# Reordering the expert stage of a two-layer diffusion backbone: tiles 0 and 1 first, half of tile 2 between them, the rest gathered beside the streamed v table

## The chip, the cores and the metric

The kernel runs on one core of a Trainium2 chip. The metric is device time in microseconds. Before the change the median of three runs is 3574.1 us (3565.07 to 3582.12). The profiled execution took 3584.9 us, and its trace spans 3583.1 us.

## The reference, cut to what matters

512 latent tokens of 1024 channels go through two layers. Each layer has a token mixer (neighbourhood attention in layer 0, a Fourier mixing in layer 1) and then a PEER expert stage, whose only lines that matter here are these:

```python
q = (xt @ w_query).reshape(t, PEER_HEADS, 2, PEER_HALF)            # 8 heads, two halves of 128
s = jnp.einsum('thpk,pek->thpe', q, sub_keys)                      # 128 scores per half
s_a, i_a = lax.top_k(s[:, :, 0], 16);  s_b, i_b = lax.top_k(s[:, :, 1], 16)
cand_s = s_a[..., :, None] + s_b[..., None, :]                     # 256 candidates
top_s, pos = lax.top_k(cand_s.reshape(...), 16)                    # 16 experts per head
g = softmax(top_s)
act = gelu(einsum('thkd,td->thk', u_tab[idx], xt))                 # 128 rows of u per token
return einsum('thk,thkd->td', g * act, v_tab[idx])                 # 128 rows of v per token
```

Both tables have 16384 rows of 1024 floats (64 MB each), and each layer has its own pair.

## The kernel before, in words

The tokens are four tiles of 128. In the expert stage every tile needs, for each of its 8 heads and each of the 16 chosen experts, one row of u per token: an indirect DMA of 128 rows of 4 KB (512 KB), issued by GpSimd (POOL, `gather`, line 581). VectorE takes the dot product of that row with the token (`dot`, line 1434). That makes 512 u gathers and 512 dots a layer. An *item* is one (tile, head) with its 16 dots, and `ORDER` lists the 32 items of a layer; a *slot* is one dot of an item, n*16+k.

The v side is done in two ways. Tiles 0 and 1 are *dense*: ScalarE, VectorE and TensorE turn indices and gates into one-hot matrices and spread them into a weight matrix per tile (`spread_0` and `keep_0` for tile 0, `spread_1` and `keep_1` for tile 1, 32 groups each), and then the whole v table is streamed by SyncE in 128 pieces of 512 KB (`value_table`, line 508) and multiplied by TensorE (line 1008). Tiles 2 and 3 are *gathered*: 128 v rows each by indirect DMA. Tile 2's rows are added by TensorE through a diagonal matrix (`add_row` of TensorE, line 937), tile 3's by VectorE in PSUM (`add_row` of VectorE, line 1551).

The order before: 24 items of tiles 0, 2 and 1 in a fixed pattern, then the 8 items of tile 3. N1 is 24. The v gathers of tile 2 stand between the u gathers, at every second slot after each of its items (`V_AT`). The groups of tile 1 (`W1_AT`) stand at slots N1*16+4 and the 31 following ones, and the v table starts when the last of these is done (`w1_ps` in line 505). From item N1+1 on, each u gather from k=4 on is followed by a v gather of the item before, and the last 4 v gathers of that item close the turn.

All order is written out in program order on each engine; there is no scheduler. The buffers are slots too: 6 rows for u and 3 for v in the first 24 items, then 3 for u, 3 for v, and 3 (later 5) for the table. A gather into a row waits until the work that read that row before is done (`u_free`, `v_pe`, `v_dve`), and on POOL everything stands in one queue. The top-k work of an item (`halves`, lines 1446 to 1461, and `choose`, lines 1470 to 1486; together a *pick*) is done on VectorE two items ahead. Scores for two heads of a tile come from a *chunk* (lines 811 to 829 on TensorE, 1125 to 1135 on ScalarE).

## Time and profile before

| What | Value |
|---|---|
| median of three runs | 3574.1 us |
| profiled execution, its own time | 3584.9 us |
| span of its trace | 3583.1 us |
| PE busy | 73% |
| VectorE (DVE) busy | 69% |
| POOL busy | 52% |
| ScalarE (ACT) busy | 27% |
| mean rate of DMA | 291 GB/s |

Busy shares are averages over the whole span. DMA-issuing is what POOL does here, and its records cover only the time in which it prepares a gather. A DMA row's waits and landings are given apart. PE being busy does not mean that it works at its peak: in the expert stage before the table it runs at a granted clock well under full.

### The profile page before, as it was taken

What the parts mean: (1) busy time and instruction counts of PE and PEld (TensorE: products, weight loads), DVE (VectorE), ACT (ScalarE), POOL (GpSimd) and SP (SyncE); (2) the same over time, 40 slices, a digit from 0 to 9 for tenths busy, and PEclk for the clock granted to TensorE, in tenths of its full rate; (3) what the DMA queues carried; (4) which work ended last, traced back from release to release, by engine and by line L of the source; (5) the groups of instructions that cost most, each with busy time, mean ns of one, the idle gap of its engine ahead of it and who ended that gap; (6) DMA issues with size and microseconds to landing.
All of it is one profiled execution on the core that took longest, in us unless ns stands there. A gap on an engine that the chain in (4) does not pass through costs nothing.

```text
span 3583.1 us, 27058 instructions
## 1 busy us (share of the span) xinstructions
PE 2630.2 (73%) x7540; PEld 1332.6 (37%) x7540; DVE 2464.1 (69%) x5309; ACT 957.2 (27%) x2169; POOL 1867.2 (52%) x1659
## 2 busy tenths in 40 slices
PE   8999997565565465499999885666554465599996
PEld 3546773222222223444443432222222224344442
DVE  3563437787888878966655438788778878866655
ACT  2003331011136575700000211111156657400000
POOL 0001214777777775544443016777777784544442
PEclk9999999788777787599999998898877786699998
DMA  8671025999999997799999147999999997899997
GB/s 298 235 257 71 1 75 177 330 324 324 339 334 340 337 351 271 236 378 386 380 389 382 67 139 250 325 337 343 328 320 335 335 336 241 287 378 373 376 393 279
DMA packets 295942, 1044.13 MB, mean 291 GB/s; under 512 B 30336, under 2 KB 30720, under 8 KB 295424
## 3 DMA queue, kind: packets, MB, share of 16 engines
q0 software_dynamic: 231744, 847.35, 65.6%
q1 hardware_dynamic: 64064, 195.21, 14.4%
q8 instruction: 57, 0.93, 0.1%
...
HBM read 1040.34 MB, written 2.10 MB: 291 GB/s over the span
## 4 chain that ended last, share of the span: by engine, by line
DMA 29%; PE 22%; POOL 21%; DVE 17%; issue 9%; ACT 1%; SPq 0%; DVEq 0%; ACTq 0%; POOLq 0%
POOL r L581 15%; DMA r<-peer_v,idx 11%; DMA modb<-peer_v,idx 11%; POOL modb L581 6%; DMA r<-peer_u,idx 5%; PE ps L937 3%; DVE r L1434 3%; DVE ps L1551 3%; PE ps L789 3%; DMA modb<-peer_u,idx 2%; PE ps L721 2%; PE ps L731 2%; PE ps L811 2%; PE ps L872 2%; PE ps L739 2%
## 5 line engine op out<-in xcount | busy, mean ns | idle before, releaser
L581 POOL DMA_INDIRECT r<-peer_u,idx x768 | 883.4, 1150 | 689.2 <-DVE r L1434 316.0
L1434 DVE CUSTOM_DVE_ANT_0 r<-r 128x1024 f32<-128x1024 f32 x768 | 925.6, 1223 | 356.7 <-DMA r<-peer_u,idx 351.9
L937 PE MATMUL ps<-r 128*128 128x512 f32 x680 | 421.1, 753 | 366.7 <-DMA r<-peer_v,idx 316.2
L581 POOL DMA_INDIRECT r<-peer_v,idx x340 | 395.8, 1164 | 285.5 <-DVE ps L1551 213.8
L1008 PE MATMUL ps<-r 128*128 128x512 f32 x1152 | 507.8, 596 | 13.0 <-DMA r<-peer_v 13.0
L1008 PE MATMUL ps<-modb,r 128*128 128x512 f32 x896 | 398.6, 597 | 17.4 <-DMA modb<-peer_v 17.3
L581 POOL DMA_INDIRECT modb<-peer_u,idx x256 | 315.7, 1233 | 128.4 <-issue 76.2
L1434 DVE CUSTOM_DVE_ANT_0 modb<-modb,r 128x1024 f32<-128x1024 f32 x256 | 308.2, 1223 | 85.1 <-DMA modb<-peer_u,idx 82.5
L937 PEld LDWEIGHTS ps<-r 128*128 128x128 f32 x680 | 138.4, 225 | 589.0 <-issue 465.3
L937 PE MATMUL ps<-modb,r 128*128 128x512 f32 x344 | 200.3, 712 | 210.5 <-ACT r L1157 112.9
L1008 PEld LDWEIGHTS ps<-r 128*128 128x128 f32 x1152 | 219.5, 191 | 292.8 <-issue 274.1
L1551 DVE SCALAR_TENSOR_TENSOR ps<-r,ps 128x1024 f32<-128x1024 f32 x168 | 216.4, 1288 | 144.7 <-DMA r<-peer_v,idx 135.2
L581 POOL DMA_INDIRECT modb<-peer_v,idx x172 | 202.5, 1177 | 144.9 <-DVE ps L1551 104.8
L1150 ACT ACTIVATE r<-r 128x16 f32<-128x16 f32 x32 | 6.9, 216 | 973.3 <-DVE r L1434 973.3
L1008 PEld LDWEIGHTS ps<-modb,r 128*128 128x128 f32 x896 | 170.4, 191 | 236.3 <-issue 224.0
L811 PE MATMUL ps<-r 128*128 128x512 f32 x512 | 235.7, 615 | 3.7 <-issue 2.4
L937 PEld LDWEIGHTS ps<-modb,r 128*128 128x128 f32 x344 | 67.6, 218 | 321.9 <-issue 185.4
L947 PE MATMUL ps<-r 128*128 128x128 f32 x512 | 89.0, 331 | 118.6 <-ACT r L1188 118.6
L1551 DVE SCALAR_TENSOR_TENSOR ps<-modb,r,ps 128x1024 f32<-128x1024 f32 x86 | 110.8, 1288 | 79.8 <-DMA modb<-peer_v,idx 77.7
L1183 ACT ACTIVATE r<-iota,r 128x128 f32<-128x128 f32 x512 | 155.6, 387 | 0.0
L957 PE MATMUL ps<-modb 128*128 128x128 f32 x352 | 86.2, 422 | 87.2 <-DVE modb L1534 77.1
L811 PEld LDWEIGHTS ps<-r 128*128 128x128 f32 x512 | 100.8, 200 | 127.9 <-issue 127.9
...
## 6 DMA issues: line engine op xcount, KB each, us to landing
...
r<-peer_u,idx POOLq DMA_INDIRECT x768, 6.1
...
```

The lines of the kernel that those rows point to most:

```text
L581: pool.indirect_dma_start(out=dst, out_offset=None, in_=table, in_offset=bass.IndirectOffsetOnAxis(ap=idx[:, t, col:col + 1], axis=0)).the ...
L721: ins = pe.matmul(dst[:, 0:width], w[:, k, blk * P:(blk + 1) * P], src[:, k, :], start=(k == 0), stop=(k == KD - 1))
L731: ins = pe.matmul(dst, lhs, w[:, k, :], start=(k == 0), stop=(k == KD - 1))
L789: ins = pe.matmul(ps[:, OUT_BANK[L][t] + half, :], lhs(k), w_out(half, k), start=(k == 0), stop=(k == KD - 1))
L811: ins = pe.matmul(ps[:, 2, :], hxT[t][:, k, :], wq[:, c4, k, :], start=(k == 0), stop=(k == KD - 1))
L937: ins = pe.matmul(ps[:, half, :], diag[:, z % 4, :], v_row[z % VS][:, half * BIG:(half + 1) * BIG], start=(z == 0), stop=(z == HK - 1), sk ...
L947: ins = pe.matmul(ps[:, 5 + g % 2, q * P:(q + 1) * P], ab0[g % 2][:, 1, q, :], ab0[g % 2][:, 0, q, :], start=True, stop=True)
L957: ins = pe.matmul(ps[:, 2 + g % 2, q * P:(q + 1) * P], ab1[g % 3][:, 1, q, :], ab1[g % 3][:, 0, q, :], start=True, stop=True)
L1008: ins = pe.matmul(ps[:, 4 + 2 * i + half, :], w_sp[i][:, a, :], d_row[D_SLOT[a]][:, half * BIG:(half + 1) * BIG], start=(a == 0), stop=(a ...
L1183: ins = act.activation(ab[:, s, q, :], iota128[:], ACT.Abs, scale=-1.0, bias=tr[0][:, s, 4 * g + q:4 * g + q + 1])
L1434: dve.tensor_tensor_reduce(u_row[c], u_row[c], hx[t], 1.0, 0.0, ALU.mult, ALU.add, out).then_inc(u_free, 1)
L1551: dve.scalar_tensor_tensor(acc, v_row[c], gate, acc, ALU.mult, ALU.add).then_inc(v_dve, 1)
```

## The change

It reorders the items and moves half of tile 2 behind the others.

- `ORDER` has first 20 items, the 16 of tiles 0 and 1 with heads 0 to 3 of tile 2 between them; then heads 4 to 7 of tile 2 and the 8 heads of tile 3. N1 becomes 20, and N3 = 24 is the first item of tile 3.
- Heads 4 to 7 of tile 2 are now added by VectorE, so that TensorE adds 64 rows a layer (NPE) and VectorE 192 (NDVE).
- The v gathers of tile 2's first three heads stand at every third slot, those of the fourth at every second.
- Chunks come earlier, two per item in some items. Tile 0's groups stand at every fourth slot from item 11 (before: every fifth from item 14).
- Items 18 and 19 each make two picks; items 20 and 21 make none (`PICK_AT`).
- A copy of tile 2's normed rows is put into a row of the table's ring (`hx2_late`), and the third piece of the table waits until the dots of item 23 are done.
- From item 27 on u has 4 rows and v has 4 (before: 3 and 3). Tile 1's one-hots have 2 buffers (before 3).
- The spread matmuls now write PSUM with a step of four floats, and the copies to the weight matrix read and write (key, token) in that order.
- Tiles 0, 1 and 2 are finished before the last row sums of tile 3 end (before: three of the four tiles after it). `dft_pos` of layer 1 is loaded after the last gathered row, not at piece 100 of the table.

```diff
-ORDER = [(0, 0), (2, 0), (0, 1), (0, 2), (2, 1), (0, 3), (0, 4), (2, 2), (0, 5), (0, 6), (2, 3), (0, 7),
+ORDER = [(0, 0), (0, 1), (2, 0), (0, 2), (0, 3), (0, 4), (0, 5), (2, 1), (0, 6), (0, 7),
...
-ORDER = ORDER + [(3, h) for h in range(PH)]
+ORDER = ORDER + [(2, h) for h in range(4, PH)] + [(3, h) for h in range(PH)]
...
+N3 = ITEM[3, 0]
+NPE = 4 * TOPK
+NDVE = (NITEM - N1) * TOPK
+PICK_AT = {N1 - 2: [N1, N1 + 1], N1 - 1: [N1 + 2, N1 + 3], N1: [], N1 + 1: []}
+N4 = 27
...
-        _at = (ITEM[2, _i] + 1) * TOPK + 5 + 2 * _m
+        _at = (ITEM[2, _i] + 1) * TOPK + 5 + (3 if _i < 3 else 2) * _m
...
-    _at = 14 * TOPK + 1 + 5 * _g
+    _at = 11 * TOPK + 1 + 4 * _g
...
-        c = s % 6 if s < N1 * TOPK else (s - N1 * TOPK) % 3
+        if s < N1 * TOPK:
+            c = s % 6
+        elif s < N4 * TOPK:
+            c = (s - N1 * TOPK) % 3
+        else:
+            c = (0, 1, 2, 6)[s % 4]
...
+    for z in range(NPE + NDVE):
+        c = z % 3 if z < NPE + (N4 - 1 - N1) * TOPK else z % 4
...
+                    if a == 2:
+                        sp.wait_ge(u_free, NROW * L + N3 * TOPK)
...
+            sp.wait_ge(v_dve, NDVE)
+            sp.dma_start(dft_pos_sb, dft_pos.rearrange("(k p) n -> p k n", p=P)).then_inc(wf_in[1], 16)
...
+                    if s == N4 * TOPK:
+                        pool.wait_ge(d_free, NKEY * L + 16)
...
-                        ins = pe.matmul(ps[:, 2 + g % 2, q * P:(q + 1) * P], ab1[g % 3][:, 1, q, :], ab1[g % 3][:, 0, q, :],
+                        ins = pe.matmul(ps[:, 2 + g % 2, :].rearrange("p (a q) -> p q a", q=4)[:, q, :],
+                                        ab1[g % 2][:, 1, q, :], ab1[g % 2][:, 0, q, :],
...
-                    act.activation(w_sp[1][:, :, 4 * g:4 * g + 4].rearrange("p a q -> p q a"),
-                                   ps[:, 2 + g % 2, :].rearrange("p (q a) -> p q a", q=4), ACT.Copy).then_inc(w1_ok, 1)
+                    act.activation(w_sp[1][:, :, 4 * g:4 * g + 4],
+                                   ps[:, 2 + g % 2, :].rearrange("p (a q) -> p a q", q=4), ACT.Copy).then_inc(w1_ok, 1)
...
+                        if (n, k) == (19, 15):
+                            act.wait_ge(u_free, NROW * L + max(s for s in range(N1 * TOPK) if U_SLOT[s] == 3) + 1)
+                            act.activation(hx2_late, hx[2], ACT.Copy).then_inc(hx2_ok, 1)
...
+                        if len(picks) == 2 and k in (3, 11):
+                            ct = halves(picks[k // 8])
+                        if len(picks) == 2 and k == 7:
+                            choose(picks[0], ct)
...
+                    if z == 4 * TOPK:
+                        dve.wait_ge(v_dve, NDVE * L + z)
+                        finish(0, 2, acc)
...
+                        if n == NITEM and k == 3:
+                            dve.wait_ge(d_free, NKEY * (L + 1))
+                            for i in range(2):
+                                finish(1 + i, i, ps[:, 4 + 2 * i:6 + 2 * i, :].rearrange("p a n -> p (a n)"))
...
-                dve.wait_ge(v_dve, HK * L + HK)
-                finish(1, 3, acc)
-                dve.wait_ge(d_free, NKEY * L + NKEY)
-                for i in range(2):
-                    finish(2 + i, i, ps[:, 4 + 2 * i:6 + 2 * i, :].rearrange("p a n -> p (a n)"))
+                dve.wait_ge(v_dve, NDVE * (L + 1))
+                finish(3, 3, acc)
```

The POOL queue where the first v gathers of layer 0 stand (peer_u and peer_v are the tables; x_ok0 and v_pe are semaphores). Before:

```order
L581 DMA modb<-peer_v,idx 128x1024 [waits x_ok0]
L581 DMA r<-peer_u,idx 128x1024 [waits u_free] x2
L581 DMA r<-peer_v,idx 128x1024
L581 DMA modb<-peer_u,idx 128x1024 [waits u_free] x2
L581 DMA r<-peer_v,idx 128x1024
L581 DMA r<-peer_u,idx 128x1024 [waits u_free] x2
L581 DMA modb<-peer_v,idx 128x1024 [waits v_pe]
```

and after:

```order
L610 DMA modb<-peer_v,idx 128x1024 [waits x_ok0]
L610 DMA r<-peer_u,idx 128x1024 [waits u_free] x3
L610 DMA r<-peer_v,idx 128x1024
L610 DMA r<-peer_u,idx 128x1024 [waits u_free]
L610 DMA modb<-peer_u,idx 128x1024 [waits u_free] x2
L610 DMA r<-peer_v,idx 128x1024
L610 DMA r<-peer_u,idx 128x1024 [waits u_free] x3
L610 DMA modb<-peer_v,idx 128x1024 [waits v_pe]
```

One v gather per three u gathers stands where one per two stood.

The SyncE queue at the start of layer 1's v table (w1_ps counts tile 1's spread groups, d_free the pieces used up). Before:

```order
L508 DMA modb<-peer_v 128x1024 [waits w1_ps]
L508 DMA modb<-peer_v 128x1024
L508 DMA r<-peer_v 128x1024
L508 DMA modb<-peer_v 128x1024 [waits d_free] x2
L508 DMA r<-peer_v 128x1024 [waits d_free]
```

and after:

```order
L536 DMA modb<-peer_v 128x1024 [waits w1_ps]
L536 DMA modb<-peer_v 128x1024
L536 DMA r<-peer_v 128x1024 [waits u_free]
L536 DMA modb<-peer_v 128x1024 [waits d_free] x2
L536 DMA r<-peer_v 128x1024 [waits d_free]
```

The third piece has a wait that it did not have, and every later piece stands behind it.

The end of layer 1's expert stage on VectorE (ps<-modb,r,ps and ps<-r,ps are row sums of v; ps<-ps,modb and xres<-xres,ps finish a tile). Before:

```order
L1551 SCALAR_TENSOR_TENSOR ps<-modb,r,ps 128x1024
L1555 TENSOR_TENSOR ps<-ps,modb 128x1024
L1557 TENSOR_TENSOR xres<-xres,ps 128x1024
L1555 TENSOR_TENSOR ps<-ps,modb 128x1024
L1557 TENSOR_TENSOR xres<-xres,ps 128x1024
L1555 TENSOR_TENSOR ps<-ps,modb 128x1024
L1557 TENSOR_TENSOR xres<-xres,ps 128x1024
L1300 TENSOR_SCALAR ss<-ss 128x4
```

and after:

```order
L1599 SCALAR_TENSOR_TENSOR ps<-r,ps 128x1024 x3
L1603 TENSOR_TENSOR ps<-ps,modb 128x1024
L1605 TENSOR_TENSOR xres<-xres,ps 128x1024
L1339 TENSOR_SCALAR ss<-ss 128x4
```

Two of the three tiles finished there have moved ahead of the last 16 row sums.

## Rows read from the trace of the kernel before

**Rows 1.** The page, costliest groups: the dots and the row sums on VectorE.

```profile
L1434 DVE CUSTOM_DVE_ANT_0 r<-r 128x1024 f32<-128x1024 f32 x768 | 925.6, 1223 | 356.7 <-DMA r<-peer_u,idx 351.9
L1551 DVE SCALAR_TENSOR_TENSOR ps<-r,ps 128x1024 f32<-128x1024 f32 x168 | 216.4, 1288 | 144.7 <-DMA r<-peer_v,idx 135.2
```

**Rows 2.** Windows by stage: span, busy of PE, PEld, DVE, ACT, POOL, clock, DMA, GB/s.

```profile
568.20:1388.00 819.80, 479.51 (x1202) 217.78 (x1201) 663.95 (x1652) 281.95 (x679) 622.60 (x510) 0.82 0.91 327
1388.00:1504.70 116.70, 61.79 (x232) 50.66 (x230) 104.49 (x266) 85.86 (x184) 57.27 (x49) 0.53 0.68 221
1504.70:1989.00 484.30, 454.02 (x1056) 201.79 (x1056) 299.37 (x472) 27.62 (x46) 207.57 (x205) 0.97 0.97 372
2139.70:2970.50 830.80, 475.97 (x1203) 216.58 (x1202) 663.48 (x1653) 281.91 (x679) 634.26 (x510) 0.82 0.91 322
...
3085.60:3564.60 479.00, 449.75 (x1056) 200.45 (x1056) 298.50 (x472) 27.63 (x46) 210.43 (x205) 0.97 0.96 366
```

**Rows 3.** Windows of items 9, 10, 11, 24, 25 of layer 0.

```profile
882.40:919.00 36.60, 23.63 (x35) 7.87 (x36) 27.62 (x69) 2.01 (x5) 28.73 (x25) 0.76 0.98 364
919.00:949.20 30.20, 18.05 (x50) 8.07 (x48) 26.87 (x67) 5.83 (x11) 23.63 (x18) 0.87 0.89 301
949.20:983.50 34.30, 18.45 (x37) 7.41 (x38) 27.33 (x70) 3.65 (x10) 26.34 (x22) 0.72 0.93 341
1388.00:1436.20 48.20, 27.69 (x101) 21.43 (x100) 39.53 (x116) 32.44 (x71) 16.49 (x17) 0.57 0.59 185
1436.20:1504.70 68.50, 34.10 (x133) 29.24 (x132) 64.96 (x151) 53.41 (x114) 40.78 (x32) 0.50 0.74 246
```

**Rows 4.** Timeline of item 10, VectorE and POOL: start, us, what, idle before.

```profile
921.24 1.22 DVE L1434 CUSTOM_DVE_ANT_0 r<-r 128x1024 f32<-128x1024 f32 x1
...
921.29 1.98 POOL L581 DMA_INDIRECT modb<-peer_u,idx  x1 [0.30 <-issue]
...
923.58 0.94 POOL L581 DMA_INDIRECT modb<-peer_u,idx  x1 [0.30 <-issue]
```

**Rows 5.** Line 1446 in item 0 of layer 0: what it waited for.

```profile
  ACT r L1135: 7.5, 1
```

**Rows 6.** Timeline of item 24: a group of tile 1 on PE and ScalarE.

```profile
1416.07 2.07 PE L957 MATMUL ps<-modb 128*128 128x128 f32 x8 [0.32 <-DVE modb L1534]
1416.65 1.23 ACT L1206 ACTIVATE r<-iota,r 128x128 f32<-128x128 f32 x4
...
1418.54 1.05 ACT L1213 ACTIVATE r<-ps 128x512 f32<-128x512 f32 x1
1419.39 1.24 ACT L1206 ACTIVATE modb<-iota,r 128x128 f32<-128x128 f32 x4
```

**Rows 7.** Windows of item 27, item 30 and the last row sums of layer 0.

```profile
1578.50:1656.20 77.70, 77.04 (x179) 33.67 (x179) 48.23 (x86) 4.22 (x7) 31.45 (x32) 1.00 0.97 376
...
1804.20:1874.10 69.90, 69.90 (x164) 30.95 (x163) 40.39 (x51) 3.18 (x5) 32.20 (x32) 1.00 1.00 389
1933.80:1988.00 54.20, 50.67 (x119) 22.10 (x117) 28.57 (x26) 0.21 (x1) 17.21 (x19) 1.00 0.89 316
```

**Rows 8.** Gathers to landing, us, in the stretches 700:1000, 1388:1436 and 1600:1900.

```profile
DMA to landing us min/median/max: 4.9/6.0/7.1
...
DMA to landing us min/median/max: 4.1/4.9/5.6
...
DMA to landing us min/median/max: 5.0/10.1/13.2
```

**Rows 9.** The table's multiplies in layer 0, and the chain from its end into layer 1.

```profile
L1008 PE MATMUL ps<-modb,r x448: 592/592/1193, 1524.7 to 1973.6; 128*128 128x512 f32 x150
...
1987.99 1.24 DVE ps L1555
...
1990.47 1.15 DVE ps L1555
...
2007.80 14.13 PE ps L674 x64
```

More of the change, by code:

```diff
@@ L60 @@
 V_AT = {}
-for _i in range(PH):
+for _i in range(4):
     for _m in range(TOPK):
-        _at = (ITEM[2, _i] + 1) * TOPK + 5 + 2 * _m
+        _at = (ITEM[2, _i] + 1) * TOPK + 5 + (3 if _i < 3 else 2) * _m
         V_AT[_at // TOPK, _at % TOPK] = _i * TOPK + _m
@@ L89, with value_slots @@
 U_SLOT, U_NTH, U_PREV, U_USES = slots()
-VS = 3
-V_USES = [len(range(c, 2 * HK, VS)) for c in range(VS)]
+def value_slots():
+    v_slot, v_nth, v_prev, used, last = [], [], [], [0] * 4, [None] * 4
+    for z in range(NPE + NDVE):
+        c = z % 3 if z < NPE + (N4 - 1 - N1) * TOPK else z % 4
+        v_slot.append(c)
+        v_nth.append(used[c])
+        v_prev.append(last[c])
+        used[c] += 1
+        last[c] = z
+    return v_slot, v_nth, v_prev, used
+V_SLOT, V_NTH, V_PREV, V_USES = value_slots()
 def dense_slots():
@@ L214, in build @@
         row = [modb[:, AF, :], modb[:, SHF, :], r3[:, 3072:4096]]
-        ab1 = [m.rearrange("p (s q n) -> p s q n", s=2, q=4) for m in row]
-        u_row = [r3[:, 1024 * i:1024 * (i + 1)] for i in range(4)] + row[0:2]
-        v_row = [modb[:, GM, :], r3[:, 4096:5120], r3[:, 5120:6144]]
-        d_row = row + [r1[:, 0:1024], r1[:, 1024:2048]]
+        ab1 = [m.rearrange("p (s q n) -> p s q n", s=2, q=4) for m in row[0:2]]
+        u_row = [r3[:, 1024 * i:1024 * (i + 1)] for i in range(4)] + row[0:2] + [r1[:, 1024:2048]]
+        v_row = [modb[:, GM, :], r3[:, 4096:5120], r3[:, 5120:6144], r2[:, 0:1024]]
+        d_row = row + [r1[:, 0:1024], r2[:, 1024:2048]]
+        hx2_late = row[2]
         w_sp = [r2[:, :].rearrange("p (a t) -> p a t", a=NKEY), r1[:, :].rearrange("p (a t) -> p a t", a=NKEY)]
@@ L306, in build @@
         atT_ok = sem("atT_ok")
-        u_in = [sem(f"u_in{i}") for i in range(6)]
-        v_in = [sem(f"v_in{i}") for i in range(VS)]
+        u_in = [sem(f"u_in{i}") for i in range(7)]
+        v_in = [sem(f"v_in{i}") for i in range(4)]
         d_in = [sem(f"d_in{i}") for i in range(5)]
@@ L332, in build @@
         hT_ok = sem("hT_ok")
-        hx3_ok = [sem(f"hx3_ok{L}") for L in range(DEPTH)]
+        hx3_ok = sem("hx3_ok")
+        hx2_ok = sem("hx2_ok")
         gd_sub = sem("gd_sub")
@@ L970, in _ @@
                 for n in range(N1 + 3):
-                    if n == 13:
+                    if n == 11:
                         pe.wait_ge(hT_ok, 2 * NT * L + 2 * NT)
@@ L989, in _ @@
                             add_row(V_AT[n, k])
[L990 to L995 removed]
+                        for i, tc in enumerate(CHUNK_AT.get(n, [])):
+                            if k == 1 + 8 * i:
+                                queries(*tc)
+                            if k == 4 + 8 * i:
+                                turn_queries(*tc)
+                            if k == 7 + 8 * i:
+                                key_scores(*tc)
                         if (n, k) in W0_AT:
@@ L1281, in _ @@
                         done_square(0, 2)
-                for i, t in ((1, 3), (2, 0), (3, 1)):
+                for i, t in ((1, 0), (2, 1), (3, 3)):
                     done_square(i, t)
@@ L1429, in dot @@
                     if s == N1 * TOPK:
-                        dve.wait_ge(hx3_ok[L], 1)
+                        dve.wait_ge(hx2_ok, L + 1)
+                    if s == N3 * TOPK:
+                        dve.wait_ge(hx3_ok, L + 1)
+                    against = hx2_late if t == 2 and n >= N1 else hx[t]
                     c = U_SLOT[s]
@@ L1619, in _ @@
                 for n in range(NITEM + 1):
-                    if n == 10:
+                    picks = PICK_AT.get(n, [n + AHEAD] if n + AHEAD < NITEM else [])
+                    if n == 8:
                         below_max(0)
```

137 lines of the change are left out of this document (66 added, 71 removed).

## The prediction

> **What bounds the kernel now.** I read the stages first, then single items, then what each item waits for.
>
> The expert stage of a layer has three parts [rows 2]. In the first (items 0 to 23, 819.8 us in layer 0, 830.8 in layer 1) gathers go alone. In the second (items 24 and 25, 116.7 us, and 115.1 between the two layer 1 windows) tile 1's one-hots are built and DMA is at its lowest, 221 GB/s. In the third (483.3 us to the last row sum at 1988.0, and 479.0) table and gathers share DMA, at 372 and 366 GB/s. The change moves work from the first part to the third. It moves no byte away, so only the pace of each part can change.
>
> The first part is paced by POOL, though the page gives POOL 52%. A gather takes 0.94 us when it is free and leaves 0.30 us to the next, but one that starts under a dot takes up to 1.98 [rows 4]. Adding 0.30 us per gather to POOL's busy time gives 36.2 of 36.6 us for the item with 25 gathers, 32.9 of 34.3 for 22 and 29.0 of 30.2 for 18, while VectorE works 27 us in each [rows 3]. The Trainium skill, SBUF — State Buffer, on the pair of ports that VectorE and GpSimd share, says that a VectorE operation with two SBUF inputs and a GpSimd operation that reads SBUF exclude each other; the dot has two such inputs, a row sum has its accumulator in PSUM. By that rule, the trace agrees: 1.98 us under a dot; and by it the row sums that move to VectorE here would block POOL no further.
>
> The third part is paced by DMA and by the rows that a gather may use. A gather lands after 10.1 us beside the table, after 6.0 in the first part and 4.9 in the thin second part [rows 8]. PE is busy for the whole item 27, but its matmuls end with the gathers only by chance of balance: the table takes from 1524.7 us to the end, about 459 us [rows 9].
>
> **The change part by part**, per layer.
>
> *First part, 20 items for 24.* The items 9 to 11 take 101.1 us, 33.7 each; 23 such items leave 44.7 of the 819.8 for item 0. In it VectorE waited 7.5 for the scores of tile 2's first chunk [rows 5]; item 1 now is tile 0's, whose scores are there, so 37.2. Items 1 to 17: a stretch of 16 v gathers at every third slot covers 46 slots; three of them are 8.6 items. They have 21.3 gathers. From rows 3 a gather costs 1.24 us and the blocking 5 to 7 us per item, so 32.5, and with POOL's rest of 0.5 to 1.4 us 33: 283.8. The other 8.4 stay at 30.3 (item 10): 254.5. The softmax work adds 1.6. Items 18 and 19 have a second pick each. Item 27 has one and item 30 none, 48.2 against 40.4 us of VectorE [rows 7], so a pick is 7.8. They take 38 and 39: 77. Sum 654.1 against the mean of 825.3: **-171.2**.
> Bounds: the 8.6 items between 31 and 34.3 (-17 to +11). The chunks and tile 0's groups that come earlier I cost at nothing: ScalarE is busy 282 of 820 us. If it does fall behind, the copy of tile 2's rows, queued behind them, holds the dots of item 20, by up to some 10 us; the second pick of item 19 (4.9 us of it after the last dot) covers that copy of about 1 us otherwise.
>
> *Second part, now items 20 and 21.* The picks are gone, 7.8 us each, and one finish of 2.5. Item 25 is full on VectorE (65.0 of 68.5), so item 21 is 57 to 58; take 57. Item 24 was ScalarE's: one group per 2.74 us [rows 6], 12 groups are 33 of its 48.2, and the rest is the wait before them. Its copy of 1.05 us writes runs of four instead of single numbers; it stays or falls to the 0.6 of a plain copy. I take 0.65, and 12 x 0.4 less: 44 us. The spread matmuls of 2.07 us now write with a step; between nothing and twice as long, I take nothing, as PE has 0.7 us free in each group. Two buffers for three cost nothing as long as PE keeps that. Sum 101 against 115.9: **-15**. Bounds: -20 to +34, the 49 us of the second rival less these 15.
>
> *Items 22 and 23, new: gathers without the table.* The first two pieces come, the third waits for the dots of item 23. Behind it in SyncE's queue stand all other pieces, and behind them only layer 1's weights; PE alone waits, and it has time, as the table needs less than what follows. VectorE has 40.4 + 7.8 us in each, and 4.2 of one-hots in item 22: floors 52.4 and 48.2. Three rows each for u and v, and the four row sums without dots that close each item, cost some us more (by how much no row shows); take 56 and 53: **109**. Bounds 101 to 124.
>
> *From item 24 on.* The table needs its 455 us (as before, with its slow start). Items 24 to 26 have the rows of before and a pick: 75 (item 27 took 77.7, item 30 without a pick 69.9). Items 27 to 29 have four rows each; DMA is at its full rate already in item 30 (389 GB/s, share 1.00), so I take 68: together 429. The first 21 us of item 30 are still beside the table, for 5 of its 16 pairs. Then a pair (u and v, dot and sum) goes alone. Its floors are 2.5 us on VectorE [rows 1], 2.48 on POOL plus about 0.35 of blocking, and 2.9 by DMA at 364 GB/s, the fastest gather-only row [rows 3]. I take 2.9: 11 pairs are 32, item 31 is 41 with its last four sums left over. The last 20 sums took 54.2 with three rows, 2.7 each [rows 7]: a landing of about 6, the sum, the next issue, over three. Over four that is 1.75 to 2.0, so 35. Sum 429 + 21 + 32 + 41 + 35 = **558**. In bytes that is 126 pieces and 266 gathers of 0.524 MB, 206 MB, at 369 GB/s. Bounds: 538 (383 GB/s throughout, the mean of items 27 and 30) and 600. POOL's new wait for piece 16 at item 27 is over by then, 225 us after the table's start.
> Parts three and four together, 667 against a mean of 481.2: **+185.8**.
>
> *The end.* Two finishes of 2.4 us move ahead [rows 9]: **-4.8**. The load of dft_pos now starts with the last sum, and layer 1's first DFT began 19.8 us after it (1988.0 to 2007.8), now about 15; 2 MB at the 372 GB/s of the third part are 5.6 us, so it is hidden.
>
> Sum: -171.2 - 15 + 185.8 - 4.8 = -5.2 a layer, -10 in all. The profiled execution took 3584.9, so 3574.5; the median of the runs lies 0.3% under it, and by the ratio of 0.9971 the new median is **3564**.
>
> A second rule speaks against the change. The spread group takes 2.07 us now [rows 6], with a contiguous output. The Trainium skill, Advanced Engine Details and Errata, PSUM Cachelines, says that any access pattern in PSUM that is not contiguous slows matmuls down much. No row here has such a pattern; what it would do is the second rival.
>
> **The rivals.**
>
> *Pairs alone are slower than 2.9 us.* Without the table, gathers go in 57 pairs a layer (32 in items 22 and 23, 25 in items 30 and 31), with three rows in the first 32. If the loop of landing, dot, sum and POOL's order sets them and not DMA, a pair takes 3.4: 0.5 x 57 = 28 us a layer, 3621 in all. For it: in item 24, gathers alone with three rows, DMA came to only 185 GB/s [rows 3]. Against it: VectorE was short there, and a landing of 4.9 to 6.0 us over three rows allows 2.7. The change turns slower than before from 3.0 us on, and measurably so from 3.15.
>
> *The stepped writes double the spread matmuls.* A group then takes 4.1 + 0.7 = 4.8 us, against 2.7 in item 20 and 3.6 in item 21: 12 x 2.1 + 16 x 1.2 + 4 x 1.2 = 49 us a layer, about 3662. That is the time by the rule above.
>
> *DMA is filled from item 20 on.* Eight rows for gathers beside five for the table keep DMA at the 383 GB/s of items 27 and 30 to the end, so that the last part is 538, and items 22 and 23 come to VectorE's floors: -28 a layer, 3508. For it: share 1.00 in item 30. Against it: once the table has ended, gathers alone have not passed 364 GB/s in any row.
>
> **How the numbers follow.** The forecast has 0.48, with 3535 to 3590 as its own range (first-part items and copies at their bounds). Filled DMA 0.22, slow pairs 0.22, slow matmuls 0.08. What a measurement of this kernel can tell from no change is 0.5%, 18 us: under 3556 is faster. That takes 0.20 of the forecast and the 0.22 of filled DMA. 0.25 of the forecast and 0.03 of slow pairs fall within; the rest, 0.30, is slower. The range that leaves out 2 in 10 is 3505 to 3620.
>
> **What would show it.** Item 20 should start about 654 us after item 0 (before, item 24 after 820); light items stay at 30, those with v at 33. Item 22 should start 101 us later, item 24 109 after that, and the last sum 558 after that. The spread group on PE should stay at 2.1 us and ScalarE's copy fall under 1.05. A pair without the table shows the first rival. I am wrong if the first part shrinks by less than 155 us, or if the table, started 109 us late, makes PE and not the gathers end last.

## The result, and the profile after

The changed kernel takes 3624.4 us (median of four runs, 3621.0 to 3633.5). The ratio to the kernel before is 1.0142, with a 95% interval of 1.0111 to 1.0174. It is slower by some 1.4%, where 3564 us was forecast and 3505 to 3620 was given as the range. The profiled execution has a span of 3631.7 us against 3583.1, that is 48.6 more.

The windows by stage answer to [rows 2]: columns are the stretch, its length, the busy time of PE, PEld, DVE, ACT and POOL, TensorE's granted clock, DMA's share and its GB/s. The changed kernel, layer 0, then layer 1. The parts are items 0 to 19, 20 and 21, 22, 23, and all from item 24 to the last row sum.

```profile
560.90:1218.50 657.60, 360.95 (x944) 177.05 (x942) 567.26 (x1448) 240.88 (x598) 495.56 (x382) 0.74 0.87 303
1218.50:1320.00 101.50, 58.28 (x233) 46.53 (x233) 86.99 (x196) 76.02 (x184) 56.59 (x50) 0.61 0.80 258
1320.00:1384.40 64.40, 15.89 (x48) 9.79 (x48) 51.74 (x100) 12.08 (x23) 37.86 (x32) 0.61 0.82 288
1384.40:1447.90 63.50, 11.26 (x20) 4.92 (x21) 47.71 (x85) 3.18 (x5) 36.73 (x32) 0.54 0.83 298
1447.90:2016.60 568.70, 426.20 (x990) 186.90 (x988) 397.14 (x629) 25.83 (x42) 285.97 (x269) 0.88 0.96 365
...
2163.40:2820.20 656.80, 362.63 (x944) 177.63 (x942) 567.52 (x1447) 240.75 (x598) 493.17 (x382) 0.74 0.87 304
2820.20:2921.70 101.50, 60.32 (x233) 48.23 (x233) 86.69 (x196) 75.90 (x184) 56.19 (x50) 0.57 0.79 260
2921.70:2986.80 65.10, 16.24 (x48) 10.05 (x48) 51.63 (x99) 12.08 (x23) 37.53 (x32) 0.60 0.81 282
2986.80:3051.10 64.30, 11.20 (x22) 4.94 (x23) 47.80 (x85) 3.18 (x5) 37.84 (x32) 0.56 0.84 298
3051.10:3618.00 566.90, 424.73 (x987) 186.63 (x985) 397.09 (x629) 25.82 (x42) 284.78 (x269) 0.88 0.95 362
```

| Term, us a layer | forecast | layer 0 | layer 1 |
|---|---|---|---|
| items 0 to 19 | 654.1 | 657.6 | 656.8 |
| items 20, 21 | 101 | 101.5 | 101.5 |
| items 22, 23 | 109 | 127.9 | 129.4 |
| from item 24 on | 558 | 568.7 | 566.9 |
| stage | 1422.1 | 1455.7 | 1454.6 |
| stage before | | 1419.7 | 1424.9 |

The stage grew by 36.0 and 29.7 us where 0 was forecast. The passage from layer 0's last sum to layer 1's first dot shrank from 151.7 to 146.8, and the end after layer 1's last sum from 18.5 to 13.7. Those are the 4.8 us of each end. Layer 0's stage began 7.4 us earlier, in a part that the change doesn't touch and whose end varies from run to run (560.6 to 569.4 us in the kernels that follow). 36.0 + 29.7 - 9.7 - 7.4 = 48.6, which is the whole difference of the spans.

So two of the four terms hold within 3.5 us, and the loss lies in items 22 and 23 and behind them. VectorE's timeline at the end of item 23 shows it: start, length, engine, line, operation, and in brackets how long the engine had been idle and what released it. L1476 is the dot, L1599 the row sum, and the lines from L1512 to L1528 the second half of a pick.

```profile
1428.04 1.23 DVE L1476 CUSTOM_DVE_ANT_0 r<-r 128x1024 f32<-128x1024 f32 x1
...
1429.28 1.29 DVE L1599 SCALAR_TENSOR_TENSOR ps<-r,ps 128x1024 f32<-128x1024 f32 x1
1431.36 1.29 DVE L1599 SCALAR_TENSOR_TENSOR ps<-modb,r,ps 128x1024 f32<-128x1024 f32 x1 [0.78 <-DMA modb<-peer_v,idx]
1436.79 1.29 DVE L1599 SCALAR_TENSOR_TENSOR ps<-r,ps 128x1024 f32<-128x1024 f32 x1 [4.15 <-DMA r<-peer_v,idx]
1439.63 1.29 DVE L1599 SCALAR_TENSOR_TENSOR ps<-r,ps 128x1024 f32<-128x1024 f32 x1 [1.55 <-DMA r<-peer_v,idx]
1441.77 1.29 DVE L1599 SCALAR_TENSOR_TENSOR ps<-modb,r,ps 128x1024 f32<-128x1024 f32 x1 [0.85 <-DMA modb<-peer_v,idx]
1442.96 0.42 DVE L1512 MAX8 r<-r 128x8 f32<-128x256 f32 x1
...
1447.97 1.23 DVE L1476 CUSTOM_DVE_ANT_0 r<-r 128x1024 f32<-128x1024 f32 x1
```

And POOL's in the same stretch:

```profile
1425.77 1.77 POOL L610 DMA_INDIRECT modb<-peer_v,idx  x1 [1.02 <-DVE ps L1599]
1428.34 1.73 POOL L610 DMA_INDIRECT r<-peer_v,idx  x1 [0.81 <-DVE ps L1599]
1430.84 0.93 POOL L610 DMA_INDIRECT r<-peer_v,idx  x1 [0.77 <-DVE ps L1599]
1432.91 0.93 POOL L610 DMA_INDIRECT modb<-peer_v,idx  x1 [1.14 <-DVE ps L1599]
...
1436.63 0.94 POOL L610 DMA_INDIRECT r<-peer_u,idx  x1 [0.30 <-issue]
1449.48 1.67 POOL L610 DMA_INDIRECT r<-peer_u,idx  x1 [11.91 <-DVE r L1476]
```

I call this place the turn of an item. Item 23's last dot starts at 1428.04 and item 24's first at 1447.97, 19.9 us later. Each row sum of the turn stands for a v row that POOL could only order once an earlier sum had given the row back, some 6 to 9 us before. The waits are 0.78 + 4.15 + 1.55 + 0.85 = 7.3 us. Then comes a pick of 4.9 us that frees no row, and POOL, its three u rows filled, has nothing to issue for 11.9 us. Another 3.8 us of waiting for u rows stand at the start of item 23, behind the turn of item 22. From the fifth dot of item 23 (1393.3 us) to its last, VectorE waited only 3.1 us for gathers: inside the item, VectorE is the pace.

### The profile page after: what moved, and what is told of

The parts are those of the page before. It is cut to its first block, busy times and chain, and to the rows that moved or that the text cites. A ratio compares the mean times of both kernels' runs of the same rounds, so it can differ in the third digit from the quotient of the medians.

```text
span 3631.7 us, 25909 instructions
## 1 busy us (share of the span) xinstructions
PE 2388.4 (66%) x7028; PEld 1241.5 (34%) x7028; DVE 2623.1 (72%) x5437; ACT 877.6 (24%) x2047; POOL 1899.8 (52%) x1659
## 4 chain that ended last, share of the span: by engine, by line
DMA 29%; DVE 22%; POOL 21%; PE 18%; issue 9%; ACT 1%; SPq 0%; DVEq 0%; ACTq 0%; POOLq 0%
POOL r L610 15%; DMA r<-peer_v,idx 15%; DMA r<-peer_u,idx 7%; POOL modb L610 6%; DVE r L1476 4%; DVE ps L1599 4%; DMA modb<-peer_v,idx 3%; PE ps L821 3%; DMA modb<-peer_u,idx 2%; PE ps L753 2%; PE ps L763 2%; PE ps L771 2%; PE ps L904 1%; DVE modb L1576 1%; DVE modb L1476 1%
## 5 line engine op out<-in xcount | busy, mean ns | idle before, releaser
L610 POOL DMA_INDIRECT r<-peer_u,idx x812 | 950.9, 1171 | 719.2 <-DVE r L1476 341.5
L1476 DVE CUSTOM_DVE_ANT_0 r<-r 128x1024 f32<-128x1024 f32 x812 | 977.7, 1223 | 294.7 <-DMA r<-peer_u,idx 290.8
L1043 PE MATMUL ps<-r 128*128 128x512 f32 x1152 | 508.9, 597 | 185.1 <-DMA r<-peer_v 185.1
L1599 DVE SCALAR_TENSOR_TENSOR ps<-r,ps 128x1024 f32<-128x1024 f32 x270 | 347.7, 1288 | 149.0 <-DMA r<-peer_v,idx 140.4
L1043 PE MATMUL ps<-modb,r 128*128 128x512 f32 x896 | 399.1, 598 | 15.5 <-DMA modb<-peer_v 15.3
L1043 PEld LDWEIGHTS ps<-r 128*128 128x128 f32 x1152 | 220.0, 192 | 465.4 <-issue 273.2
L970 PE MATMUL ps<-r 128*128 128x512 f32 x336 | 246.4, 875 | 195.4 <-DMA r<-peer_v,idx 151.9
L610 POOL DMA_INDIRECT modb<-peer_u,idx x212 | 279.7, 1319 | 121.4 <-issue 58.2
L1476 DVE CUSTOM_DVE_ANT_0 modb<-modb,r 128x1024 f32<-128x1024 f32 x212 | 254.9, 1223 | 54.7 <-DMA modb<-peer_u,idx 53.3
L1043 PEld LDWEIGHTS ps<-modb,r 128*128 128x128 f32 x896 | 170.8, 192 | 234.5 <-issue 222.9
L843 PE MATMUL ps<-r 128*128 128x512 f32 x512 | 234.8, 613 | 3.7 <-issue 2.4
L970 PE MATMUL ps<-modb,r 128*128 128x512 f32 x176 | 126.2, 857 | 109.5 <-DMA modb<-peer_v,idx 74.1
L1599 DVE SCALAR_TENSOR_TENSOR ps<-modb,r,ps 128x1024 f32<-128x1024 f32 x112 | 144.1, 1287 | 71.8 <-DMA modb<-peer_v,idx 49.5
L970 PEld LDWEIGHTS ps<-r 128*128 128x128 f32 x336 | 79.3, 261 | 321.3 <-issue 231.7
L980 PEld LDWEIGHTS ps<-r 128*128 128x128 f32 x512 | 95.4, 271 | 212.1 <-ACT r L1223 194.8
L843 PEld LDWEIGHTS ps<-r 128*128 128x128 f32 x512 | 100.1, 199 | 125.8 <-issue 125.8
## 6 DMA issues: line engine op xcount, KB each, us to landing
r<-w_query SPq DMA_DIRECT2D x8, 2048.0 KB, 11.7
r<-bias_in SPq DMA_DIRECT2D x3, 2048.0 KB, 10.7
```

Of the source, the lines that this page charges most:

```text
L610: pool.indirect_dma_start(out=dst, out_offset=None, in_=table, in_offset=bass.IndirectOffsetOnAxis(ap=idx[:, t, col:col + 1], axis=0)).the ...
L843: ins = pe.matmul(ps[:, 2, :], hxT[t][:, k, :], wq[:, c4, k, :], start=(k == 0), stop=(k == KD - 1))
L970: ins = pe.matmul(ps[:, half, :], diag[:, z % 4, :], v_row[c][:, half * BIG:(half + 1) * BIG], start=(z == 0), stop=(z == NPE - 1), skip_g ...
L980: ins = pe.matmul(ps[:, 5 + g % 2, :].rearrange("p (a q) -> p q a", q=4)[:, q, :], ab0[g % 2][:, 1, q, :], ab0[g % 2][:, 0, q, :], start=T ...
L1043: ins = pe.matmul(ps[:, 4 + 2 * i + half, :], w_sp[i][:, a, :], d_row[D_SLOT[a]][:, half * BIG:(half + 1) * BIG], start=(a == 0), stop=(a ...
L1476: dve.tensor_tensor_reduce(u_row[c], u_row[c], against, 1.0, 0.0, ALU.mult, ALU.add, out).then_inc(u_free, 1)
```

## The experiments

Lines, items and us are those of layer 0 unless said. "Items" are measured from first dot to first dot. All ratios are to the kernel before, on the same chip.

### The table's wait

The third table piece no longer waits for item 23. The dots of items 20 to 23 are taken against tile 3's rows and the copy of tile 2's rows is left out, so the output isn't the reference's.

```
-                    if a == 2:
-                        sp.wait_ge(u_free, NROW * L + N3 * TOPK)
```

> The changed kernel with the third piece of the v table no longer waiting for the dots of item 23 (items 20 to 23 take their dots against tile 3's normed rows instead of a copy of tile 2's, so their results are not the reference's; same instructions otherwise, less the copy). The table starts about 100 us earlier in each layer. Theory A (the loss lies in the gap that POOL leaves between items that have three u rows, and gathers alone are slow wherever they stand): items 22 and 23 go from 64 to about 75 us each beside the table, the table ends some 100 us earlier, items 28 and 29 go alone at 56 to 60, and the sum is the same within 10 us a layer: 3605 to 3640. Theory B (DMA capacity that the waiting table leaves idle is the loss): 25 to 35 us less a layer, 3555 to 3575.

Measured: 3621.3 us, ratio 1.0104 (1.0062 to 1.0147); its interval and that of the changed kernel overlap. The table began two items earlier, and items 22 and 23 took 72.3 and 77.6 us beside it. In exchange half of item 28 (57.0 us) and all of item 29 went alone. Item 29 of this kernel:

```profile
1831.60:1887.00 55.40, 0.00 (x0) 0.00 (x0) 47.20 (x85) 3.18 (x5) 36.72 (x32) 0.50 0.85 303
```

The stage took 1453.2 us for 1455.7, in layer 1 1442.3 for 1454.6. So the delayed table is at most a part of the loss: 2.5 and 12.3 of the 36.0 and 29.7 us, where theory B wanted 25 to 35 a layer. But the row gives a price: an item alone, with a pick and the same 47 us of VectorE, takes 55.4 us with four rows and 63.5 with three.

### The pick ahead of the turn

```
+                        if n > N1 and k == 11 and picks:
+                            choose(picks[-1], ct)
...
-                    if picks:
+                    if picks and n <= N1:
                         choose(picks[-1], ct)
```

> The changed kernel with the second half of a pick moved in items 21 to 29 from the item's end (behind four row sums without dots) to slot 11. Nothing is removed. Theory A: POOL's gap of 9 to 12 us at the turn of items 22, 23 and 24 shrinks by about 5 us each, items 22 and 23 go from 64 to 59, items beside the table hardly change: 10 to 20 us less in all, near 3610. Rival C (VectorE's amount of work sets these items, not its order): no change, 3625 within 6.

Measured: 3583.5 us, ratio 0.9985 (0.9963 to 1.0006). That is 1.5% under the changed kernel, more than any theory had. The pick moves in items 22 to 29, as item 21 has none. Not an instruction is fewer; the stage is 19.1 and 33.4 us shorter in the two layers. Of that, items 22 and 23 have 2.0 us in layer 0 (63.6 and 62.3) and 3.7 in layer 1 (63.7 and 62.0); most of it is beside the table, where items 24 to 29 took 422.6 and 411.6 us for 436.2 and 436.7. So the gain isn't where theory A had it: it wanted 5 us off each of items 22 and 23 and next to nothing beside the table. Items 24 to 29 together, and item 27 alone:

```profile
1444.10:1866.70 422.60, 414.86 (x959) 182.40 (x958) 290.11 (x507) 20.14 (x32) 210.59 (x193) 0.99 1.01 395
1662.00:1729.70 67.70, 67.70 (x159) 29.99 (x158) 48.07 (x85) 4.22 (x7) 35.08 (x32) 1.00 1.01 399
```

And item 27 of the changed kernel:

```profile
1669.30:1741.50 72.20, 72.20 (x169) 31.92 (x168) 48.00 (x85) 4.22 (x7) 33.90 (x32) 1.00 1.00 387
```

DMA moved 399 GB/s in the one and 387 in the other. While POOL has no free row, only the table's pieces are left to DMA; my reading, which no run here tests by itself, is that a shorter turn fills just these gaps.

### The old layout of the spread groups

The same edit is made for tile 0's groups.

```
-                        ins = pe.matmul(ps[:, 2 + g % 2, :].rearrange("p (a q) -> p q a", q=4)[:, q, :],
+                        ins = pe.matmul(ps[:, 2 + g % 2, q * P:(q + 1) * P],
...
-                    act.activation(w_sp[1][:, :, 4 * g:4 * g + 4],
-                                   ps[:, 2 + g % 2, :].rearrange("p (a q) -> p a q", q=4), ACT.Copy).then_inc(w1_ok, 1)
+                    act.activation(w_sp[1][:, :, 4 * g:4 * g + 4].rearrange("p a q -> p q a"),
+                                   ps[:, 2 + g % 2, :].rearrange("p (q a) -> p q a", q=4), ACT.Copy).then_inc(w1_ok, 1)
```

> The changed kernel with the spread matmuls writing PSUM contiguously again and the copies writing single numbers 512 bytes apart, as before the change. Expected by the trace of the changed kernel: the copy goes from 0.58 back to 1.04 us, the spread matmuls stay at about 2.1 us a group in both layouts, item 20 goes from 40.7 to 44 to 47 us and item 21 stays: 8 to 16 us more in all, 3632 to 3640. Rival (stepped PSUM writes slow the matmuls): the spread groups become clearly shorter than in the changed kernel and the whole is not slower.

Measured: 3641.2 us, ratio 1.0146 (1.0105 to 1.0188), not to be told from the changed kernel (the kernel before took 3590.4 us on this chip, 3576.4 on the other). The groups by line, changed kernel (stepped writes, copy of runs of four):

```profile
L990 PE MATMUL ps<-modb x256: 274/421/582, 1232.9 to 1331.3; 128*128 128x128 f32 x128
...
L1248 ACT ACTIVATE r<-ps x32: 575/578/599, 1234.1 to 1331.8; 128x512 f32<-128x512 f32 x32
```

and the old layout:

```profile
L990 PE MATMUL ps<-modb x252: 275/421/583, 1237.8 to 1339.9; 128*128 128x128 f32 x126
...
L1248 ACT ACTIVATE r<-ps x31: 1008/1038/1083, 1239.0 to 1338.9; 128x512 f32<-128x512 f32 x31
```

The median spread matmul is 421 ns either way. The copy is 0.58 us for 1.04, and items 20 and 21 took 104.6 us with the old layout, 101.5 with the new. In layer 1 it is 105.3 for 101.5. So the layout is worth 3 to 4 us a layer in these items, the 8 to 16 us expected of the whole don't show in the ratio, and the rival of stepped writes has fallen.

### Six of tile 2's heads in the first part

`ORDER` has 22 items first and 10 behind them, so that the two items with one-hots are tile 2's last heads and nothing goes alone ahead of the table.

```
-ORDER = [(0, 0), (0, 1), (2, 0), (0, 2), (0, 3), (0, 4), (0, 5), (2, 1), (0, 6), (0, 7),
-         (1, 0), (1, 1), (2, 2), (1, 2), (1, 3), (1, 4), (1, 5), (2, 3), (1, 6), (1, 7)]
+ORDER = [(0, 0), (0, 1), (2, 0), (0, 2), (0, 3), (2, 1), (0, 4), (0, 5), (2, 2), (0, 6), (0, 7),
+         (2, 3), (1, 0), (1, 1), (2, 4), (1, 2), (1, 3), (1, 4), (1, 5), (2, 5), (1, 6), (1, 7)]
...
-NPE = 4 * TOPK
+NPE = 6 * TOPK
```

> The changed kernel with six heads of tile 2 in the first part instead of four (22 items first, two heads of tile 2 and tile 3 behind). The table's wait for the last dot of tile 2 then falls on the time at which tile 1's weights are ready anyway, and no item of gathers stands between. All else as in the changed kernel. Theory A: first part 722 us, 101 for tile 1's groups, then about 570 from item 24: 1393 a layer against 1455 and 1420 before, that is 3500 to 3520 in all. Rival D (bytes and VectorE's sums set the layer wherever the split is): no better than the kernel before, 3570 or more.

Measured: 3561.2 us, ratio 0.9929 (0.9905 to 0.9953). It beats the kernel before, but the 3500 to 3520 of theory A are missed by over 40 us. Most of that is the first part: its 22 items took 743.1 and 746.5 us where 722 was expected, and what follows item 23 577.9 and 568.5 where 570 was. The windows of items 24 to 29 and of all behind them:

```profile
1405.70:1852.30 446.60, 426.45 (x993) 190.47 (x994) 294.85 (x522) 29.04 (x50) 200.88 (x193) 0.97 0.98 378
...
1852.30:1983.60 131.30, 27.46 (x64) 11.80 (x63) 106.26 (x123) 5.70 (x10) 81.70 (x76) 0.62 0.88 325
```

The six items beside the table take 74.4 us each, 72.7 in the changed kernel; items 30, 31 and the rest, 131.3 us, are still nearly all alone.

### Four rows where the gathers go alone

Two rows that only the table's first pieces use serve as a fourth u row and a fourth v row from slot 8 of item 22 on. Pieces 0 and 1 wait for item 23 in return, and POOL at slot 8 of item 22 for tile 1's last spread group.

```
+        elif (N3 - 2) * TOPK + 8 <= s < N3 * TOPK:
+            c = (0, 1, 2, 5)[s % 4]
...
+        if NPE + 24 <= z < NPE + 48:
+            c = (0, 1, 2, 4)[z % 4]
```

> The changed kernel, with four rows instead of three for the u and for the v gathers from slot 8 of item 22 to the end of item 23 (the two rows that table pieces 0 and 1 use; so these two pieces also wait for item 23). Theory A (a gather alone is paced by the loop of landing, dot or sum and next issue over the rows there are): items 22 and 23 fall from 64.4 and 63.5 us towards the 57.0 and 55.4 that items alone with four rows took when the table went ahead of them: about 61 and 56, 10 to 12 us a layer, a ratio to the kernel before of 1.007 to 1.009 for 1.0142. Theory B (VectorE's own load of 48 to 52 us and its order set the items, rows don't): both items within 2 us of what they were, ratio 1.013 to 1.015. In both the table ends ahead of the gathers, so its later start costs nothing; if that is wrong, item 30 gets longer by about 5 us.

Measured: 3618.0 us, ratio 1.0130 (1.0096 to 1.0165). Item 23 in layer 0 and in layer 1:

```profile
1388.20:1443.90 55.70, 0.00 (x0) 0.00 (x0) 47.14 (x85) 3.18 (x5) 35.69 (x31) 0.50 0.87 308
2977.20:3034.60 57.40, 0.00 (x0) 0.00 (x0) 47.38 (x85) 3.18 (x5) 38.67 (x31) 0.50 0.86 302
```

It lost 7.8 and 6.9 us with VectorE's work unchanged, so theory B falls for it. Item 22 stayed (65.8 and 65.6), where theory A wanted 61. One reason stands at its slot 12: where the count goes from three to four, two v gathers in a row use the same row (modb), and the second can't be ordered before the first is summed. VectorE's two sums and POOL's gather between them:

```profile
1359.15 1.29 DVE L1605 SCALAR_TENSOR_TENSOR ps<-modb,r,ps 128x1024 f32<-128x1024 f32 x1
...
1365.80 1.29 DVE L1605 SCALAR_TENSOR_TENSOR ps<-modb,r,ps 128x1024 f32<-128x1024 f32 x1 [4.15 <-DMA modb<-peer_v,idx]
...
1360.70 1.74 POOL L614 DMA_INDIRECT modb<-peer_v,idx  x1 [4.44 <-DVE ps L1605]
```

That is a price of this edit, and so item 22 doesn't tell whether more rows would shorten it. What VectorE waited for in item 23, row sums then dots, changed kernel:

```profile
L1599 DVE SCALAR_TENSOR_TENSOR ps<-r,ps x10: 1279/1288/1291, 1397.8 to 1439.6; 128x1024 f32<-128x1024 f32 x10
...
  DMA r<-peer_v,idx: 6.6, 3
  DMA modb<-peer_v,idx: 1.9, 3
...
  DMA r<-peer_u,idx: 5.8, 5
```

and with four rows:

```profile
L1605 DVE SCALAR_TENSOR_TENSOR ps<-r,ps x8: 1279/1288/1290, 1401.8 to 1435.3; 128x1024 f32<-128x1024 f32 x8
...
  DMA r<-peer_v,idx: 2.0, 2
...
  DMA modb<-peer_v,idx: 1.4, 2
...
  DMA r<-peer_u,idx: 1.9, 1
  DMA modb<-peer_u,idx: 0.6, 1
```

14.3 us of waiting became 5.9, and these 8.4 answer to the 7.8 that the item lost. The turn, last dot to next dot, went from 19.9 to 14.3 us. The gain in the whole is 0.1% by the ratios, within their intervals, theory A's 1.007 to 1.009 lies outside the interval, and theory B's 1.013 to 1.015 within it; the profiled stages are 7.5 and 15.7 us shorter. So the rows are shown to set item 23, and what they bring the whole kernel is too small for these runs to show.

### Four rows and the early pick together

> The changed kernel with both edits: four rows from slot 8 of item 22 to the end of item 23, and the early choose. Theory A (in items alone the rows and the turn are separate losses that add): item 23 goes from 63.5 us (four rows alone gave 55.7 and 57.4) to 54, item 22 to 62 to 64, items 24 to 29 to 70 on average as with the early choose alone; ratio 0.996 to 0.998. Theory B (they are one loss, since either one gives POOL a row to go on with): item 23 stays at 56 to 57 and the ratio at 0.9985.

Measured: 3570.6 us, ratio 0.9975 (0.9956 to 0.9993), an interval that holds both theories' ratios. Item 23 took 55.2 and 53.6 us (54 expected by A, 56 to 57 by B), items 24 to 29 420.7 and 413.3 together (422.6 and 411.6 with the early pick alone). Item 23 in both layers:

```profile
1390.00:1445.10 55.10, 0.00 (x0) 0.00 (x0) 47.08 (x85) 3.18 (x5) 36.07 (x31) 0.50 0.87 307
2971.20:3024.70 53.50, 0.00 (x0) 0.00 (x0) 47.11 (x85) 3.18 (x5) 35.56 (x31) 0.50 0.89 313
```

In layer 1 the early pick takes 3.8 us more off item 23 beside the four rows (57.4 to 53.6), so the two losses add there; in layer 0 it takes 0.5 (55.7 to 55.2), between the theories. The gain ahead of the table is partly returned: the table begins and ends later, and item 30, 50.0 us with the early pick alone, took 54.0.

### The early pick in the kernel before

Its `choose` stands behind slot 11 by the same edit as above. The edit takes hold from item 25 on, for the picks of items 27 to 31, one item more than its expectation says; item 25 took 69.6 and 70.0 us for 68.5 and 68.7.

> The kernel before the change, with the choose step of items 28 to 31 behind slot 11 of items 26 to 29 instead of behind their last four row sums. Theory A (the turn of an item is a stall of its own, whatever the order of heads): 3.5 us an item as in the changed kernel with the same edit, 14 us a layer, about 28 in all, ratio 0.992. Theory B (in the kernel before, the value table's matmuls end within 4 us of the last row sum, and 1024 of them at 0.424 us are 434 us of the table's 459): the gathers get ahead, and PE ends the layer: at most 10 us a layer, ratio 0.994 to 0.998, with the last row sum waiting less and the table's end unchanged. Theory C (the gain came from the changed order alone): ratio 0.999 to 1.001.

Measured: 3569.0 us, ratio 0.9983 (0.9957 to 1.0009). Theory A's 0.992 lies outside the interval. The ratio alone doesn't tell B from C, but the trace does. Items 26 to 29 of both layers, 299.5 and 300.5 us before, in this kernel:

```profile
1510.50:1800.10 289.60, 276.27 (x645) 124.03 (x646) 195.29 (x352) 24.24 (x40) 137.14 (x128) 0.96 0.98 377
3087.40:3376.60 289.20, 275.67 (x645) 124.08 (x646) 195.27 (x353) 24.24 (x40) 137.31 (x128) 0.96 0.98 376
```

The turn is shorter here too, 9.9 and 11.3 us a layer, so it isn't the changed order's own loss. But of layer 0's 9.9 only 4.7 were left by the last sum at 1989.1. The table's multiplies in layer 0:

```profile
L1008 PE MATMUL ps<-r x576: 592/592/1220, 1540.2 to 1994.2; 128*128 128x512 f32 x192
```

They now end 5 us behind the last row sum. In layer 0 the kernel before sits on two bounds at once, and freeing the one shows the other: theory B. In layer 1, where the table ended 14 us ahead of the last sum and now 7, the part from item 26 to the last sum is 6.7 us shorter.

### Six heads with the early pick, and the fourth rows earlier

Both edits from above; the second of these kernels also has a lower number:

```
-N4 = 27
+N4 = 25
```

> The changed kernel with six of tile 2's heads in the first part (22 items there, 10 behind it) and with the choose step behind slot 11 from item 23 on. With six heads alone the ratio was 0.9929, with the early choose alone 0.9985 for 1.0142. Theory A (both gains add, as no gather goes alone between the one-hots and the table any more and each turn is shorter): 3 to 4 us off each of items 24 to 29, 20 us a layer, ratio 0.982 (0.979 to 0.986). Theory B (the table's matmuls, 434 us from the start of item 24, then end last): gathers end within 5 us of the table, and the ratio stays at 0.987 or above.

Measured: 3519.9 us, ratio 0.9840 (0.9807 to 0.9873), theory A. Items 24 to 29 took 420.0 us for 446.6; the last sum is at 1971.2, 83 us after the table's end.

> As the run with six heads and the early choose, and the fourth rows are used from item 25 on instead of item 27 (piece 16 of the table is through by then). Theory A (rows pace the gathers beside the table too): items 25 and 26, 73 to 78 us with three rows, fall to the 67 to 70 of items with four rows: 8 to 12 us a layer, 0.4 to 0.6% under the run it is compared with. Theory B (beside the table DMA's bandwidth sets the pace): the same time within 0.2%. If POOL's wait for piece 16 comes too early, item 24 or 25 gets longer by up to 15 us instead.

Measured: 3524.4 us, ratio 0.9862 (0.9834 to 0.9889), the same within the intervals. Items 25 and 26 fell from 75.9 and 70.0 to 73.1 and 66.6 us (76.5 and 71.5 to 70.3 and 66.0 in layer 1), 6.2 and 11.7 us a layer for the 8 to 12 of theory A. But item 24 rose from 70.3 to 83.7 (67.3 to 82.7 in layer 1). POOL's waits in it, in us, times and longest:

```profile
POOL r L610 <- issue: 20.1, 16, 15.5
```

One stand of 15.5 us with no releaser that the profile shows, where all others are 0.3: this fits POOL's wait for piece 16 at item 25's first gather, which holds the v gathers of item 24 queued behind it. Rows are worth 3 to 6 us an item beside the table also, and what they brought here was paid for by the wait.

### Seven heads with the early pick

```
-         (2, 3), (1, 0), (1, 1), (2, 4), (1, 2), (1, 3), (1, 4), (1, 5), (2, 5), (1, 6), (1, 7)]
+         (2, 3), (1, 0), (1, 1), (2, 4), (1, 2), (1, 3), (2, 5), (1, 4), (2, 6), (1, 5), (1, 6), (1, 7)]
...
-NPE = 6 * TOPK
+NPE = 7 * TOPK
```

> The changed kernel with seven of tile 2's heads in the first part (23 items there, 9 behind it) and the early choose. The table's 1024 matmuls took 445 us in layer 1 and 452 to 460 in layer 0 of every kernel run, whatever was gathered beside them, unless a wait held them; with six heads and the early choose the last row sum came 83 and 92 us after the table's last matmul, all of it gathers alone. Theory A (each item that leaves the part behind the table's start costs 34 us in the first part and saves the 50 of an item alone, as long as the table ends first): last row sum 12 to 16 us earlier per layer and still 30 us behind the table, ratio 0.976 (0.973 to 0.979) for 0.984. Theory B (the first part gets so dense with gathers of v that its items grow by what is saved): ratio 0.982 to 0.986.

Measured: 3502.8 us, ratio 0.9810 (0.9775 to 0.9845): 1.9% faster than the kernel before and 3.3% than the changed one. The gain over six heads (0.9840) is within the intervals by the ratio. The last row sum is 11.8 and 16.8 us earlier in the stages of the two traces, 34 and 41 us behind the table's last multiply, close to theory A. Its two costs were both a little short: the seventh head added 40.2 and 35.5 us to the first part, not 34, and took 52 off what follows, not 50. The total of 0.976 that I had put on it was too good, and the interval reaches into both theories' ranges. The table of layer 1, in this kernel and with six heads:

```profile
L1043 PE MATMUL ps<-r x576: 592/592/697, 3006.4 to 3443.0; 128*128 128x512 f32 x192
L1043 PE MATMUL ps<-modb,r x448: 592/592/1192, 2997.4 to 3432.7; 128*128 128x512 f32 x150
```

```profile
L1043 PE MATMUL ps<-r x576: 592/592/697, 2986.5 to 3421.6; 128*128 128x512 f32 x192
L1043 PE MATMUL ps<-modb,r x448: 592/592/1190, 2976.8 to 3411.3; 128*128 128x512 f32 x150
```

From the first start in the one group to the last in the other they take 445.6 and 444.8 us. So the table needs the same time, and the gathers behind it fewer.

## Why the prediction was wrong

Neither sign of being wrong that the prediction named came: the first part shrank by 162.2 and 174.0 us, over 155, and the gathers, not PE, end last. What failed lies elsewhere.

*The first part* held: 657.6 and 656.8 us for 654.1. In both layers light items were 28.5 to 31.4, items with v 32 to 36, items 18 and 19 37 and 38. Item 0 was 37.2, as the wait of [rows 5] gone left it. The mechanism held too: POOL's 495.6 us busy and 0.30 for each of its 382 gathers are 610 of the 657.6. And the row sums block POOL no further: in the changed kernel's trace the 197 gathers that start under a row sum took at most 0.95 us each, while the 485 that start under a dot of an r row took 1.67 in the median and up to 1.99.

*Items 20 and 21* held: 40.7 + 60.8 for 44 + 57. The sum is right by two misses of 3 to 4 us that cancel. The copy was 0.58 us for the 0.65 taken. The copy now writes runs of four: the Trainium skill, Advanced Engine Details and Errata, SBUF Cachelines, says that accesses which stay in one 16-byte line run at full pace; by that rule, the 0.58 for 1.04 us agrees. The Trainium skill, Advanced Engine Details and Errata, PSUM Cachelines, on which the second rule of the prediction rested, says that access that isn't contiguous slows matmuls down significantly; with a step of four elements, the median matmul of 421 ns in both layouts doesn't bear that out. The second rival (3662 us) fell with it: a group took 2.08 us on PE with the step and 2.05 without.

*Items 22 and 23* are the step that failed: "take 56 and 53: 109", with bounds of 101 to 124, measured 127.9 and 129.4. I had added some us for "three rows each for u and v, and the four row sums without dots that close each item", on VectorE's floors of 52.4 and 48.2. The floors were right (51.7 and 47.7 busy). The some us were 12.7 and 15.8. I had weighed the rows by an average, a landing of 4.9 to 6.0 us over three rows, 2.7 a pair, and an average holds only in an even flow. The turn isn't even: four sums in a row want four v rows out of three, and land 6 to 9 us after their orders; then the pick frees nothing. Four rows removed 7.8 and 6.9 us of item 23, the early pick alone 1.2 and 2.3, and both together brought it to 55.2 and 53.6, about where the forecast had put it. For item 23 the cause is shown by runs: the rows first, the pick behind them. For item 22 it is argued only: it stayed at 62.5 to 65.8 in both kernels with four rows, which begin at its slot 8 with a wait of their own.

*From item 24 on* was short by 10.7 and 8.9 us. Items 24 to 29 took 436.2 for 429. The three with three rows were 3.6 under their 225, the three with four rows, 72.2, 73.1 and 69.5, were 10.8 over their 204; the early pick brought them to 67.7, 67.1 and 69.9, so the turn has a share in this term too. The last 20 sums took 41.6 for 35; items 30 and 31 with 90.9 were 3 under the 94 of the sum, though the table didn't reach into item 30, as its last multiply came 430 us after the start of item 24 and not 450. The window of the last 20 sums answers to the third row of [rows 7]:

```profile
1975.00:2016.60 41.60, 0.00 (x0) 0.00 (x0) 33.21 (x29) 2.51 (x5) 16.83 (x18) 0.50 0.74 253
```

They come at 2.08 us each. A landing of 5.9 us, a sum of 1.29 and POOL's next issue of 0.94 make 8.1 over four rows, 2.03 each. I had put 35 us, 1.75 each, the low end of my own range of 1.75 to 2.0. That cost 6.6 us, nearly as much as the 7.2 of items 24 to 29.

*The ends* held, 4.9 and 4.8 us for 4.8, and dft_pos stayed hidden.

*The rivals.* The first one, slow pairs, is what happened in sign and in its main place, with the three rows named. That its total fits so well (3621 for 3624) is in part luck: 12.5 of its 28 us a layer lay in items 30 and 31, which came out 3 under the forecast, and what made up for them lay in the larger price of items 22 and 23, in items 27 to 29 and in the last sums, which it didn't name. Its price was not 3.4 us for all pairs: items 22 and 23 took 4.0 a pair, item 30 with four rows and no pick 3.2. DMA filled from item 20 on fell: the share was 0.80 to 0.83 in items 20 to 23. Stepped writes fell. What I held against the first rival was the average of 2.7; the row for it, 185 GB/s in item 24 [rows 3], I set aside as VectorE's, and that left the turn unlooked at, though every item beside the table has one, as the early pick in the kernel before shows (9.9 and 11.3 us a layer over four items).

*Why four heads lose and seven gain.* A tile 2 item of the first part is itself a light one, 28.5 to 31.3 us, but its 16 v gathers lie in the items behind it and lengthen those. Four heads taken out shortened the first part by 162.2 and 174.0 us, that is 41 and 44 a head; two put back lengthened it by 85.5 and 89.7. Behind the first part, a head costs what an item costs where nothing else bounds: 64 with three rows alone (items 22, 23), 50 to 55 at the end with four. The four heads of the change added 198.0 and 203.6 us there, 50 to 51 a head. Only with the table as the bound would they cost nothing, and with four heads first the table's last multiply is 139 us ahead of the last sum at 2016.6. With eight heads first the two are 4 us apart in layer 0 and 14 in layer 1, with seven and the early pick 34 and 41. The sum had both costs in it; what it lacked was 20 us in items 22 and 23 and 10 behind them.
